# ScalarE's order inside a slot of the last block: evictions of chain and inverse, then front and norm parts, then the blocks' work

## The diff under test

ScalarE's queue alone. Inside a slot, the front part and the norm part now come before the blocks' work (`slot`). The front parts also move by one slot: the part numbered r runs in slot r+1, except part 0, which stays in slot 0, now ahead of the blocks' work there. So a front part keeps its place relative to the blocks' work, and the chain and inverse evictions of the following slot pass it. No instruction is added or taken away by hand, and the other engines' programs are as before.

```diff
@@ -2036,11 +2036,11 @@
                         turned_v(s + 1)
                     if 0 <= s + 1 < 8:
                         middle(s + 1, r)
-                    slot(s, r)
-                    if s + 2 < 8 and (s, r) != (-2, 0):
-                        front(s + 2, r)
+                    if s + 2 < 8 and r != 1 and (s, r) != (-2, 0):
+                        front(s + 2, r - 1 if r else 0)
                     if 1 <= s:
                         gn(s - 1, r + 8 if s == 8 else r)
+                    slot(s, r)
                     if 2 <= s and r == 0:
                         rwkv_y_hi(s - 2)
```

## The computation

```python
def _rwkv7_scan(r, decay, k, v, kk, b):
    def step(state, inp):
        r_t, w_t, k_t, v_t, kk_t, b_t = inp
        sk = jnp.einsum('bhvk,bhk->bhv', state, kk_t)
        state = (state * w_t[:, :, None, :] - sk[..., None] * b_t[:, :, None, :]
                 + v_t[..., None] * k_t[:, :, None, :])
        return state, jnp.einsum('bhvk,bhk->bhv', state, r_t)
...
def _rwkv7_branch(ts, og, mu, w0, w2, a0, a2, k_k, k_a, r_k, gn_g, gn_b, w_o):
    r, k, v, w_low, a_low = jnp.split(_token_shift(ts, mu), RWKV_SPLITS, axis=-1)
    w_pre = (w0 + jnp.tanh(w_low) @ w2).astype(f32)
    decay = jnp.exp(-jnp.exp(-jax.nn.softplus(-w_pre) - 0.5))
    a = jax.nn.sigmoid((a0 + a_low @ a2).astype(f32))
    kk = (k * k_k).astype(f32).reshape(hd)
    kk = kk / jnp.maximum(jnp.sqrt(jnp.sum(kk * kk, axis=-1, keepdims=True)), L2_EPS)
...
    o = _rwkv7_scan(r, decay.reshape(hd), k, v, kk, kk * a)
    o = _layernorm(o, gn_g.reshape(RWKV_HEADS, RWKV_HEAD), gn_b.reshape(RWKV_HEADS, RWKV_HEAD), GN_EPS)
    o = o + jnp.sum(r * k * r_k.astype(f32), axis=-1, keepdims=True) * v
    o = o.reshape(bsz, seq, D_RWKV).astype(og.dtype) * jax.nn.silu(og)
    return o @ w_o
```

## The kernel as it stood

| | |
|---|---|
| time, median of 3 | 1025.99 us (1025.6 to 1026.08) |
| the profiled execution's own time | 1026.02 us |
| its span | 1024.2 us |
| busy of the span: TensorE matmul, weight load | 98%, 91% |
| busy of the span: VectorE, ScalarE | 85%, 59% |
| granted TensorE clock, mean | 0.999 of full |

### One profiled run, no edit

The page is one execution under the profiler, slowest core; times in us unless marked ns, Lnnn a source line. Parts: engine busy times, 40 slices in busy tenths (PEclk is TensorE's granted clock), DMA queues, the critical chain, the costliest instruction groups (busy, mean ns, idle before and its releaser), DMA issues.

```text
span 1024.2 us, 25000 instructions
## 1 busy us (share of the span) xinstructions
PE 999.9 (98%) x10690; PEld 931.0 (91%) x10690; DVE 867.6 (85%) x1447; ACT 602.3 (59%) x875; POOL 18.3 (2%) x38
## 2 busy tenths in 40 slices
PE   7999999999999999999999999999999999999997
PEld 6999999898989989999999999999999998889996
DVE  7865699898989886998999899899999999865474
ACT  7755663545456766634444478557558567676444
POOL 2000000000000000000000000000000000000000
PEclk9999999999999999999999999999999999999999
DMA  9662457767554515477675727334234232234531
GB/s 278 219 195 98 160 190 231 250 227 234 199 189 151 173 51 177 160 241 236 234 235 195 214 88 235 123 115 136 85 122 128 86 125 85 84 125 158 166 131 42
DMA packets 136076, 168.26 MB, mean 164 GB/s; under 512 B 3217, under 2 KB 125329, under 8 KB 135729
## 3 DMA queue, kind: packets, MB, share of 16 engines
q1 hardware_dynamic: 132080, 153.44, 46.2%
q0 software_dynamic: 3904, 13.50, 3.9%
HBM read 164.83 MB, written 2.10 MB: 163 GB/s over the span
## 4 chain that ended last, share of the span: by engine, by line
PE 66%; DVE 23%; ACT 6%; issue 2%; DMA 1%; POOL 0%; DVEq 0%; SPq 0%; ACTq 0%; POOLq 0%
PE banks L353 13%; PE banks L318 8%; PE banks L355 7%; PE banks L319 7%; PE banks L320 7%; DVE hf L2673 6%; DVE w_parts L304 3%; DVE w_parts L280 3%; PE banks L676 2%; PE bank L676 2%; PE banks L678 2%; PE bank L680 2%; PE bank L678 2%; PE banks L680 2%; ACT w_parts L275 1%
## 5 line engine op out<-in xcount | busy, mean ns | idle before, releaser
L280 DVE TENSOR_TENSOR w_parts<-raw,w_parts 128x2048 fp32r<-128x2048 f32 x95 | 217.1, 2289 | 27.3 <-ACT w_parts L275 26.8
L353 PE MATMUL banks<-x_parts,w_parts 128*128 128x512 f32 x640 | 227.1, 399 | 0.0
L318 PE MATMUL banks<-x_parts,w_parts 128*128 128x256 f32 x704 | 211.8, 301 | 0.0
L319 PE MATMUL banks<-x_parts,w_parts 128*128 128x256 f32 x736 | 208.2, 283 | 0.0
L320 PE MATMUL banks<-x_parts,w_parts 128*128 128x256 f32 x704 | 199.0, 283 | 0.0
L275 ACT ACTIVATE w_parts<-raw 128x2048 fp32r<-128x2048 f32 x95 | 180.9, 1906 | 3.5 <-PE banks L831 2.1
L355 PE MATMUL banks<-x_parts,w_parts 128*128 128x256 f32 x640 | 180.1, 281 | 0.0
L353 PEld LDWEIGHTS banks<-x_parts,w_parts 128*128 128x128 f32 x640 | 120.4, 188 | 28.9
L319 PEld LDWEIGHTS banks<-x_parts,w_parts 128*128 128x128 f32 x736 | 141.0, 192 | 0.5 <-issue 0.5
L318 PEld LDWEIGHTS banks<-x_parts,w_parts 128*128 128x128 f32 x704 | 134.4, 191 | 7.5 <-issue 0.6
L320 PEld LDWEIGHTS banks<-x_parts,w_parts 128*128 128x128 f32 x704 | 134.6, 191 | 0.0
(11 more groups left out here) (418 smaller groups left out, 2409.7 us busy)
## 6 DMA issues: line engine op xcount, KB each, us to landing
raw<-in_ffn_w_up SPq DMA_DIRECT2D x44, 1024.0 KB, 5.1
raw<-in_w_in SPq DMA_DIRECT2D x36, 1024.0 KB, 5.4
raw<-in_ffn_w_down SPq DMA_DIRECT2D x22, 1024.0 KB, 5.8
big<-in_ada_w_t POOLq DMA_DIRECT2D x24, 512.0 KB, 3.9
raw<-in_gla_w_in SPq DMA_DIRECT2D x11, 1024.0 KB, 5.6
raw<-in_attn_w_qkv SPq DMA_DIRECT2D x6, 1024.0 KB, 5.0
raw<-in_gla_w_out SPq DMA_DIRECT2D x4, 1024.0 KB, 5.0
raw<-in_attn_w_out SPq DMA_DIRECT2D x4, 1024.0 KB, 4.9
```

The costliest lines, as they stand in the source:

```text
L280: eng.tensor_tensor(WL[:, n % RING, :, :], RAW[:, n % RING, :, :], WH[:, n % RING, :, :].bitcast(F32), ALU.subtract).then_inc(w_lo_ready, 1)
L318: nc.tensor.matmul(ps, wh, xh, start=start, stop=False)
L319: nc.tensor.matmul(ps, wh, xl, start=False, stop=False)
L353: nc.tensor.matmul(PS[bank + m].rearrange("p (a t) -> p a t", a=2), WH[:, s, k, ms], XP[:, :, k, :], start=k == 0, stop=False, skip_group_ ...
```

## Expected

TensorE and VectorE were taken as both nearly full in the last block, ScalarE mattering only where one waits for it. With 1.0 us gained of at most about 2, the forecast was 1025.0 us, range 1023.3 to 1026.7.

## On the chip

The edit hardly moved the run time (+0.18%).

The changed kernel took 1027.61 us (median of 18 runs, 1026.99 to 1029.04), the kernel before 1025.93 us (18 runs, 1025.52 to 1026.16). The ratio is 1.0018, 95% interval 1.0011 to 1.0025: slower by 1.7 us, where 1.0 us less was forecast. The times of after are spread wider: its six longest executions, 1027.93 us and above, show a mean granted TensorE clock of 0.996 or 0.997, the other twelve 0.998 or 0.999, with a median of 1027.46 us.

A forecast was written before the change was run, and what follows sets the result against it.

The forecast's parts named there:

- the cost is in slot 0: Slot 0 on ScalarE: sigmoids now precede the 1.06 us rounding half, which ran ahead of their wait for TensorE.
- The gain: TensorE's waits for ScalarE's right-hand side, 1.8 us at weight loads and 0.8 us at matmuls, nearly vanish; 1.0 us gained.
- VectorE's pace: Where VectorE has only 0.24 us idle in 30, it sets the pace; gained time there becomes another TensorE wait.
- The sigmoids of slot 0: Slot 0 on ScalarE: most of the delay to the 1.06 us rounding half fits into ScalarE's own idle time.
- The strongest way to a slower end: Slot 0's 1.06 us reaches the first evictions in seven steps: adds 7.4 us, 1032.4 us; slower by over 0.2%: 0.10.

## Looking back

### Why the prediction was wrong

The main cause of the slowdown, 1027.61 us against 1025.93 us, is the norm part of slot 9 (the reciprocal root of the group norm, 2.1 us with its table load), which the change put ahead of that slot's two rounding halves on ScalarE. VectorE needs both halves for the rest (a weight less its rounded half) that it computes in slot 10. In step 2 it took them up only 0.82 us after they were done, and was busy for 29.46 of the 30 us from 780. So it now waits 1.03 us there, and 0.23 us in step 4. With this one part put back behind the blocks' work and all else changed, the kernel took 1026.23 us; with the norm parts alone moved, it took 1027.24 us, against 1025.84 us for the kernel before on the same chip. A part of the wait is won back: VectorE's delay falls from 1.42 to 0.89 us by step 3, as it no longer waits 0.35 us for TensorE on the way. The rest stays: with this one part put back, VectorE starts the convolution branch's norm 1.15 us earlier than after the whole change.

**The step that failed: "the cost is in slot 0".** The prediction looked for the change's cost only where the sigmoids of slot 0 now run ahead of a rounding half. The change also puts the norm parts ahead of the blocks' work; the prediction gave them no term and no reason for leaving them out. The norm part of slot 9 measured 1.3 to 1.4 us. The trace of the kernel before would have given a first size: in step 2 the halves of slot 9 end at 782.41 us, VectorE takes them up 0.82 us later, and 2.1 us were to be put in front of them.

**The gain: the waits went, the time did not.** Forecast was that TensorE's waits for the right-hand side that ScalarE evicts, 1.8 us at the weight loads and 0.8 us at the matmuls, would nearly vanish and give 1.0 us. They vanished wholly. But with the front parts alone moved the kernel took 1026.15 us against 1025.84 us, no gain. The prediction had said that VectorE's pace would turn part of the gain into another wait of TensorE. It left nothing of it: the matmuls' wait for VectorE's state copy grew from 1.4 to 2.7 us. That was shown from the other side: with 7 of 31 taps left out on VectorE, the same move made the kernel 1.63 us faster, 1021.30 against 1022.93 us. The Trainium skill ("Perfetto Trace Analysis", Identifying the Most-Contended Engine) advises to optimize the engine with the highest occupancy first, and to read it for VectorE from the busy share and for TensorE from the weight loads. From 720 to 870 us this case agrees: VectorE was busy for 29.46 to 29.83 of every 30 us, the weight loads for 26.09 to 28.00 us, and the move paid only once VectorE had been relieved. Over the whole span, with 85% against 91%, the same reading points to TensorE, so that it had to be made by stretch.

**The front's move had a cost too, which the prediction left out.** It let the evictions of chain and inverse pass a front part, and so a front part now stands behind their waits. In step 4 the chain's eviction waits 0.44 us for TensorE, the front's exponentials come later, and VectorE waits 0.71 us for them instead of 0.19 us. With the front parts alone moved, VectorE goes there from 0.31 us ahead of the kernel before to 0.20 us behind it.

**The sigmoids of slot 0.** The forecast was that most of their rounding half's delay fits into ScalarE's idle time. No cost of it shows in the time: ScalarE's wait ahead of the sigmoids grew from 1.5 to 10.0 us in all, and yet putting the sigmoids back changed nothing (1027.55 us), and with them and the other front parts moved but the norm parts put back the whole loss was 0.3 us. The strongest way to a slower end that the prediction named, up to 7.4 us from slot 0, was the wrong place; the slower end came from slot 9.

**What stays open.** The 0.3 us that the front's move left by itself is too small for these runs to tell from none. The trace puts it at VectorE's longer wait for the exponentials in step 4, but no run took that wait away alone.

### What to carry to other kernels

When a queue is reordered, list every pair of neighbours that is swapped, and for each one that now comes later look up who takes its result and how much later; where that engine is full, delay beyond that slack is lost, but for what the engine's next waits for others take up. A part that lets another pass also takes over that one's waits. A wait taken from one of two engines that are both full is worth nothing until the other has room: look at the other's idle time in the same stretch before pricing the gain. An engine with a third of its time free still sets the pace by the order in which it hands things over.

### What the runs showed of the hardware

A switch of ScalarE's function table took no more than the load's own 1.28 us: in step 2 of the changed kernel the eviction ahead of it starts at 779.89 and lasts 0.60 us, the load starts at 780.51, 0.02 us behind its end, and the next function at 781.80.

VectorE stood only a little ahead of TensorE as the limit. The 56 taps left out took 19.0 us off VectorE's busy time (867.6 to 848.6 us), yet the time fell by 3.05 us, as TensorE was then the fuller engine (29.84 of the 30 us from 750, against 27.26 for VectorE). In the chain of work that ended last, VectorE's share fell from 23% to 9%.

In one execution a long idle time of TensorE was followed by a lower clock. In the profiled one with only the sigmoids of slot 0 put back (1028.18 us) TensorE stood idle for 1.74 us until 868.58, waiting for the state copy; from 869.8 to 873.1 us its granted clock was 0.50, the lower of its two levels (1.2 of 2.4 GHz), and VectorE's next eviction of the inverse, which waited 0.74 us for TensorE, fell back by another 0.82 us. After the whole change the idle time at this place was 1.76 us, and the clock stayed at 1.00 in the profiled execution (1027.78 us). In the kernel before it was 1.06 us. Such a fall may lie behind the longest executions of the changed kernel, which have the lower mean clock (0.996 or 0.997); that is not shown.
